# Two transformer blocks on one core: attention taken in pairs of heads, which alternate between halves of the array

**Profile.** One profiled execution on the slowest core, in us unless ns is written; L12 is line 12 of the kernel. 1 busy time (PEld: TensorE's weight loads), 2 busy tenths in 40 slices (PEclk: granted clock), 3 DMA queues, 4 the chain that ended last, 5 costly groups with the idle time before them and its releaser, 6 DMA issues.

```text
span 1273.6 us, 16633 instructions
## 1 busy us (share of the span) xinstructions
PE 1245.7 (98%) x5568; PEld 1005.8 (79%) x5568; DVE 626.7 (49%) x856; ACT 504.1 (40%) x728; POOL 552.7 (43%) x311
## 2 busy tenths in 40 slices
PE   7899999999999999999999999999999999999997
PEld 5677778888888888888777777788888888888876
DVE  6598655432133313375475522256577336632654
ACT  5244534543123222254454444444455224422444
POOL 5283123444444344455322355555345534444441
PEclk9999999999999999999999999999999999999999
DMA  6742113332333233234211223343233333333211
GB/s 187 96 130 90 34 34 100 99 98 79 105 98 99 83 116 95 67 103 116 83 34 42 59 68 88 91 132 116 83 99 99 100 99 99 99 99 96 78 57 67
DMA packets 219505, 115.14 MB, mean 90 GB/s; under 512 B 4195, under 2 KB 217921, under 8 KB 219457
## 3 DMA queue, kind: packets, MB, share of 16 engines
q1 hardware_dynamic: 219441, 114.50, 31.6%
q10 hardware_dynamic: 16, 0.00, 0.0%
HBM read 112.39 MB, written 2.10 MB: 90 GB/s over the span
## 4 chain that ended last, share of the span: by engine, by line
issue 42%; PE 32%; POOL 19%; DMA 2%; SPq 2%; DVE 1%; ACT 1%; POOLq 1%; DVEq 0%; ACTq 0%
PE ps L1153 32%; POOL w_lo L463 19%; DMA w_stage<-in_w_in 2%; SPq L429 1%; POOL mid L456 0%; DVE h_lo L788 0%; SPq L375 0%; POOLq L519 0%; ACT w_hi L543 0%; POOLq L461 0%; DVE xT L807 0%; DVE mid L1140 0%; ACT h_hi L569 0%; DVE mid L1009 0%; PE ps L1421 0%
## 5 line engine op out<-in xcount | busy, mean ns | idle before, releaser
L463 POOL TENSOR_TENSOR w_lo<-w_stage,w_hi 128x1024 fp32r<-128x1024 f32 x218 | 534.5, 2462 | 694.6 <-ACT w_hi L543 694.5
L1153 PE MATMUL ps<-h_hi,w_hi 128*128 128x512 f32 x1104 | 437.9, 397 | 3.2 <-DVE h_lo L788 1.9
L1153 PE MATMUL ps<-h_hi,w_lo 128*128 128x512 f32 x1104 | 430.2, 390 | 0.0
L1153 PE MATMUL ps<-h_lo,w_hi 128*128 128x512 f32 x1104 | 430.1, 390 | 0.0
L543 ACT ACTIVATE w_hi<-w_stage 128x1024 fp32r<-128x1024 f32 x218 | 227.0, 1056 | 365.6 <-PE ps L1153 356.6
L1153 PEld LDWEIGHTS ps<-h_hi,w_hi 128*128 128x128 f32 x1104 | 207.5, 188 | 57.4 <-issue 12.4
L1153 PEld LDWEIGHTS ps<-h_lo,w_hi 128*128 128x128 f32 x1104 | 207.6, 188 | 43.9 <-issue 2.2
L1153 PEld LDWEIGHTS ps<-h_hi,w_lo 128*128 128x128 f32 x1104 | 207.4, 188 | 43.4
L1153 PE MATMUL ps<-g_hi,w_hi 128*128 128x512 f32 x544 | 212.1, 390 | 4.8 <-DVE g_lo L1074 2.9
L1153 PE MATMUL ps<-g_lo,w_hi 128*128 128x512 f32 x544 | 211.7, 389 | 0.0
L1153 PE MATMUL ps<-g_hi,w_lo 128*128 128x512 f32 x544 | 211.7, 389 | 0.0
(11 more groups left out here) (141 smaller groups left out, 751.8 us busy)
## 6 DMA issues: line engine op xcount, KB each, us to landing
w_stage<-in_w_up SPq DMA_DIRECT2D x66, 512.0 KB, 3.8
w_stage<-in_w_in SPq DMA_DIRECT2D x50, 512.0 KB, 3.9
w_stage<-in_w_down SPq DMA_DIRECT2D x32, 512.0 KB, 3.6
w_stage<-in_w_gate SPq DMA_DIRECT2D x22, 512.0 KB, 3.8
w_stage<-in_w_out SPq DMA_DIRECT2D x16, 512.0 KB, 3.5
w_stage<-in_w_down SPq DMA_DIRECT2D x16, 384.0 KB, 3.0
mid<-in_x SPq DMA_DIRECT2D x8, 256.0 KB, 6.2
w_stage<-in_w_attn_branch SPq DMA_DIRECT2D x8, 256.0 KB, 2.7
```

Source lines behind the costliest of these rows:

```text
L463: pool.tensor_tensor(w_lo[:, s, c], w_stage[:, s, c], low_of(w_hi[:, s, c]), ALU.subtract).then_inc(w_lo_ready, 1)
L1153: ins = pe.matmul(bank(par if banks is None else banks, m), a, b, start=first and i == 0, stop=last and i == 2)
```

**Old kernel.**

- runs: 1278.41 us median of 3 (1275.68 to 1279.85)
- profiled execution: span 1273.6 us from first to last instruction; its time around the span is not listed apart
- TensorE busy: 1245.7 us, 98%
- VectorE, ScalarE, GpSimd busy: 626.7 us (49%), 504.1 us (40%), 552.7 us (43%)
- stretch of units, first block: 104 to 170 us
- stretch of units, second block: 619 to 714 us

**Computes.**

```python
def first_block(x, ...):
    h = rms_norm(x, norm1_g)
    q, k, v, u = split(h @ w_in)              # 8 heads of 64; u: 512 wide
    q, k = rms_norm(q, q_norm_g), rms_norm(k, k_norm_g)
    a = neighbourhood_attention(q, k, v, rpb) # 8 rows x 64 columns of tokens; each sees all rows, 16 columns
    p = multiscale_pool(u, w_pool, pool_scale)
    x = x + concat([a, p]) @ w_out
    h2 = rms_norm(x, norm2_g)
    return x + (silu(h2 @ w_gate) * (h2 @ w_up)) @ w_down

def second_block(x, ...):
    xn = rms_norm(x, mix_norm)
    q, k, v, cb, cc, cx, ga, gc = split(xn @ w_in + b_in)
    attn = sliding_window_attention(q, k, v, sinks)   # 8 heads, 2 key heads, window 128, a sink per head
    conv = cb * causal_depthwise_conv(cc * cx, conv_w)
    merged = sigmoid(ga) * (attn @ w_attn) + sigmoid(gc) * (conv @ w_conv)
    h = x + merged @ w_out
    ...                                               # a gated FFN with a convolution of three taps
    return rms_norm(h, final_norm)
```

**Patch.** TensorE's program for attention is written in pairs of units. `unit1` and `unit2` are renumbered, so that units 2p and 2p+1 are an even and an odd head on the same two query blocks. `score_pair` issues the scores of both heads in turns: head A's matmul for the first query block (rows 0 to 63, bank 4), head B's (rows 64 to 127, bank 5), then both for the second block. `value_pair` does the same with the values: each matmul of head A (columns 0 to 63, lower half of bank 7's partitions) is followed by the same one of head B (columns 64 to 127, upper half). The loops step by two. The order in a pair is now, first block: scores of u and u+1, projections and pool matmul of turn u, values of u-4 and u-3, transposes of u-2, projections and pool matmul of turn u+1, transposes of u-1. Second block: scores of u and u+1, values of u-4 and u-3, transposes of u-2, projections of turn u, transposes of u-1, projections of turn u+1. Scores of a pair wait for `scores_read` of all units before it, values for `pt_ready` of both of theirs. VectorE and ScalarE keep their programs; one index of ScalarE's sink follows the new numbering.

```diff
         def unit1(u):
-            return u // 2, ((3, 0) if u % 2 == 0 else (1, 2))
+            return 2 * (u // 4) + u % 2, ((3, 0), (1, 2))[u // 2 % 2]
         def unit2(u):
-            return u // 2, ((0, 1) if u % 2 == 0 else (2, 3))
+            return 2 * (u // 4) + u % 2, ((0, 1), (2, 3))[u // 2 % 2]
...
+            def score_pair(u, unit, queries, keys):
+                for i in range(2):
+                    for e in range(2):
+                        h, bs = unit((u + e) % UNITS)
+                        r = slice(HD * e, HD * e + HD)
+                        b = bs[i]
+                        ins = pe.matmul(ps[:, 4 + e, i * 256:(i + 1) * 256], queries(r, h, b), keys(r, h, b),
+                                        start=True, stop=True)
+                        if i == 1:
+                            ins.then_inc(scores_done, 1)
+            def value_pair(u, unit, pt, value, keys):
-                pe.wait_ge(pt_ready, u + 1)
+                pe.wait_ge(pt_ready, u + 2)
                 if u % 4 == 0 and u:
                     pe.wait_ge(heads_ready, u // 4)
-                rows = slice(HD * (h % 2), HD * (h % 2) + HD)
+                bs = unit(u % UNITS)[1]
                 for i, b in enumerate(bs):
                     seen = [(s, j) for s, j in enumerate(keys(b)) if j >= 0]
                     for s, j in seen:
+                        for e in range(2):
+                            h = unit((u + e) % UNITS)[0]
+                            ins = pe.matmul(ps[HD * e:HD * e + HD, 7, b * P:(b + 1) * P], value(h, j),
+                                            pt[:, e, (2 * i + s) * P:(2 * i + s + 1) * P],
+                                            start=(s, j) == seen[0], stop=(s, j) == seen[-1])
+                            if (i, s) == (1, seen[-1][0]):
+                                ins.then_inc(pv_done, 1)
...
-            for u in range(SPAN):
+            for u in range(0, SPAN + 1, 2):
...
                 if u < UNITS:
+                    if u:
+                        pe.wait_ge(scores_read, u)
+                    score_pair(u, unit1, lambda r, h, b: q1[r, h // 2, b * P:(b + 1) * P], keys_of1)
                 if u:
                     beside_unit(BESIDE1[u])
...
+                pool_matmul(u)
+                if u >= 4:
+                    value_pair(u - 4, unit1, pt1, lambda h, j: v1[:, j, h * HD:(h + 1) * HD], keys1)
                 if 2 <= u < UNITS + 2:
                     turn_probs(u - 2, p1)
-                if u >= LAG:
-                    values(u - LAG, *unit1(u - LAG), pt1, lambda h, j: v1[:, j, h * HD:(h + 1) * HD], keys1)
+                if u + 1 < SPAN:
+                    beside_unit(BESIDE1[u + 1])
+                    pool_matmul(u + 1)
+                if 2 <= u < UNITS + 2:
+                    turn_probs(u - 1, p1)
...
+            for u in range(0, SPAN + 1, 2):
                 g = UNITS + u
                 if u < UNITS:
+                    pe.wait_ge(scores_read, g)
+                    score_pair(g, unit2, lambda r, h, b: q2[r, h // 2, b * P:(b + 1) * P], keys_of2)
...
+                if u >= 4:
+                    value_pair(g - 4, unit2, pt2, ...)
                 if 2 <= u < UNITS + 2:
                     turn_probs(g - 2, p2)
-                if u >= LAG:
-                    values(g - LAG, *unit2(u - LAG), pt2, ...)
                 beside_unit(BESIDE2[u])
+                if 2 <= u < UNITS + 2:
+                    turn_probs(g - 1, p2)
+                beside_unit(BESIDE2[u + 1])
```

More of the change, by code:

```diff
@@ L281, in ffn_plan @@
             return plan
-        LAG = 3
-        SPAN = UNITS + LAG
+        SPAN = UNITS + 3
         def beside(first, count, units):
@@ L715, in _ @@
                     act.activation(exp_sink[:, g % 2, :], neg_max[:, g % 2, :], ACT.Exp,
-                                   bias=sink[:, u // 2:u // 2 + 1]).then_inc(sink_done, 1)
+                                   bias=sink[:, unit2(u)[0]:unit2(u)[0] + 1]).then_inc(sink_done, 1)
                 if 2 <= u < UNITS + 2:
@@ L1262, in turn_probs @@
                 ins.then_inc(probs_turned, 1)
-            def values(u, h, bs, pt, value, keys):
-                pe.wait_ge(pt_ready, u + 1)
+            def score_pair(u, unit, queries, keys):
[10 more added lines that the diff above has]
+                pe.wait_ge(pt_ready, u + 2)
                 if u % 4 == 0 and u:
                     pe.wait_ge(heads_ready, u // 4)
-                rows = slice(HD * (h % 2), HD * (h % 2) + HD)
+                bs = unit(u % UNITS)[1]
                 for i, b in enumerate(bs):
@@ L1283, in beside_unit, with keys_of1, pool_matmul @@
                         step(n % 2, [m], kk, H, kk == 0, kk == KC - 1)
-            for u in range(SPAN):
+            def keys_of1(r, h, b):
+                keys = by_chunk(k1[r, h // 2, :])
+                return keys[:, b - 1:b + 1] if b else keys[:, 0:4:3]
+            def pool_matmul(u):
+                if u in POOL_AT:
+                    g = POOL_AT[u]
+                    pe.wait_ge(pool_in, g + 1)
+                    pe.matmul(ps[:, g, :], w_pool_sb[:, g, :], u_pad[:, g % 2, PAD:PAD + T], start=True,
+                              stop=True).then_inc(pool_mm, 1)
+            for u in range(0, SPAN + 1, 2):
                 if u == 0:
@@ L1305, in _ @@
                     pe.wait_ge(pool_w_landed, 16)
[L1306 to L1310, removed]
+                pool_matmul(u)
+                if u == 2:
+                    pe.wait_ge(v_ready, 4)
+                if u >= 4:
+                    value_pair(u - 4, unit1, pt1, lambda h, j: v1[:, j, h * HD:(h + 1) * HD], keys1)
                 if 2 <= u < UNITS + 2:
-                    if u == 2:
-                        pe.wait_ge(v_ready, 4)
                     turn_probs(u - 2, p1)
-                if u >= LAG:
-                    values(u - LAG, *unit1(u - LAG), pt1, lambda h, j: v1[:, j, h * HD:(h + 1) * HD], keys1)
+                if u + 1 < SPAN:
[3 more added lines that the diff above has]
+                    turn_probs(u - 1, p1)
             def panels(n0, pairs, operands, order=None, first=0):
@@ L1364, in _, with keys_of2 @@
             pe.wait_ge(k2_ready, 1)
-            for u in range(SPAN):
+            def keys_of2(r, h, b):
+                keys = k2[r, 0 if h // 4 == h % 2 else 1, :]
+                return keys[:, (b - 1) * P:(b + 1) * P] if b else twice(keys[:, 0:P])
+            for u in range(0, SPAN + 1, 2):
                 g = UNITS + u
                 if u < UNITS:
[L1368 to L1377, removed]
+                    pe.wait_ge(scores_read, g)
+                    score_pair(g, unit2, lambda r, h, b: q2[r, h // 2, b * P:(b + 1) * P], keys_of2)
+                if u == 2:
+                    pe.wait_ge(v_ready, 5)
+                if u >= 4:
+                    value_pair(g - 4, unit2, pt2, lambda h, j: v2[:, j, h // 4 * HD:(h // 4 + 1) * HD],
+                               lambda b: (b - 1, b))
                 if 2 <= u < UNITS + 2:
-                    if u == 2:
-                        pe.wait_ge(v_ready, 5)
                     turn_probs(g - 2, p2)
-                if u >= LAG:
-                    values(g - LAG, *unit2(u - LAG), pt2,
-                           lambda h, j: v2[:, j, h // 4 * HD:(h // 4 + 1) * HD], lambda b: (b - 1, b))
                 beside_unit(BESIDE2[u])
+                if 2 <= u < UNITS + 2:
+                    turn_probs(g - 1, p2)
+                beside_unit(BESIDE2[u + 1])
             def branches(n):
```

**After the run.** The edit saved 2.2% of the run time.

The changed kernel takes 1250.36 us (median of 4 runs, 1249.58 to 1250.83), the kernel before 1278.88 (4 runs, 1275.68 to 1279.85): a ratio of 0.9781, interval 0.9767 to 0.9796, 28.5 us less by the medians. The forecast was 1253, its own range 1248 to 1257.

What follows compares the result with a forecast made beforehand. TensorE's order of work was taken to bound both attention stretches, with VectorE next in block 1. Savings of 17.2 (block 2) and 9.7 (block 1) less 1.1 for waits gave 25.8 us: 1253 us, range 1247 to 1270 (own range 1248 to 1257).

Steps and rivals of the forecast that it cites:

- 1, forms: Both attention blocks: fewer changes of matmul form (array shape) on TensorE; 6.8 us saved in block 2.
- 2 and 3, the halves: Scores alternating row halves, values column halves, overlap at crossings: 5.2 us saved by each in block 2.
- as passes stay in order, only the pairs at crossings overlap: Block 2 scores: eight passes take five steps, 1.075 us in place of 1.72, saving 0.645 a pair.
- B: Halves overlap only in part: crossings save less, or rows overlap and columns do not; 1260 or 1261 us; chance 0.28.
- C: Passes in different halves run one after another, only form changes are saved: 9.6 us in all, 1269 us; chance 0.18.
- D: Array drains at each crossing between halves, costing 24.5 us against 9.6 saved: 1293 us, slower; chance 0.12.
- 4, block 1: First attention block: larger of TensorE's need and VectorE's work per pair, 8.8 us less, plus tail 0.9: 9.7 us.
- The tail: End of block 1: VectorE's chain stays, the pool matmul no longer waits behind values; 0.9 us less.
- 5, waits: Scores waiting for VectorE, values for ScalarE's copies: mostly hidden; one late handover allowed, 1.1 us.
- the outcome "same": Whole kernel: no difference that can be told, about 0.3% (3.8 us); chance 0.06 in all.

**Why the prediction was right, step by step.**

- **1, forms: right.** 6.8 us forecast for block 2; 6.7 measured alone.
- **2 and 3, the halves: right in the main, too small.** Forecast 5.2 + 5.2 = 10.4 us in block 2; measured 88.04 - 75.69 = 12.4. The step that failed reads "as passes stay in order, only the pairs at crossings overlap". A matmul of two passes does not hold up the other half's: two instructions run side by side with both passes each. By that the terms are 8 x 4 x 0.215 = 6.9 for the scores and 4 x (8 + 6) x 0.109 = 6.1 for the values, 13.0. Rivals B, C and D fall by the same rows: eight score passes take 1.06 us, and sixteen value passes, which all use the same rows of the array, 1.03. The rule of the Trainium skill ("TensorE: Matmul & The Clock Gate", Part 3, "What overlaps and what doesn't"), that a load overlaps a running matmul only in another row group, would leave the column halves no gain; the 1.03 us does not agree with it.
- **4, block 1: total near, its parts not.** The pairs: 45.3 forecast, 45.7 measured. TensorE needs less than I put (four and eight steps, not five and nine), VectorE more: 46.5 us in the stretch before, 49.6 after, 3.0 of it as its scaling falls into GpSimd's instructions. So pair 2 is VectorE's as well, beside the forecast's 0, 4 and 6. I had carried VectorE's busy times over as if they were fixed. The tail was forecast 0.9 shorter and is 0.8 longer. I followed VectorE's chain through it and took it as what sets the end; the values behind it wait for ScalarE's copy, and the clock falls. The first read of the stretch comes 0.5 later as well (1.71 us behind the start, 1.17 before). In all 7.0 of the 9.7.
- **5, waits: right for block 2, too small for block 1.** Block 2 has 0.2 us without TensorE work, as forecast. In block 1 TensorE waits 9.2 us: 3.4 for VectorE's reads, which the pairs' count holds already, 4.9 for copies, in place of the 1.1 allowed.
- **The sum.** 17.2 + 9.7 - 1.1 = 25.8 forecast; 19.1 + 7.0 = 26.1 measured, less the 1.5 of the half clock ahead. That it agrees so well is luck: two errors of some 2 us cancel (block 2 by 1.9 too small, block 1 with its 1.1 by 1.6 too large). The 28.5 us of the medians hold 3.7 more than the two spans, from where the profiled executions lie among their runs; no step of the sum forecast that.
- **C's price** of 1269 failed as it stood (1278.8), because the forms' gain was eaten by a late read and the half clock around it. The prediction named the case (handovers late by more than 5 us) and gave the outcome "same" 0.05 of C's 0.18.

**What to carry to other kernels.**

If one head's matmul leaves half of the array's rows or columns empty, alternate it with another head's in the other half: here both then cost the time of one (eight score passes 1.06 us, 1.92 with both heads in the same half), and an alternation by four passes was fine enough. Before a faster TensorE is counted at its full worth, work out for each stretch who is next, and look there for idle time in TensorE: a wait cost its own length and, in several of these traces, a stretch of half clock behind it (3.4 us behind the tail's waits of 0.78 and 1.62, 6.8 behind one of 3.34; behind the 2.04 of pair 0 none in the changed kernel and 3.4 with block 1 changed alone). Independent matmuls put into the tail's gaps took the half clock and the longest wait away.

**What was not expected of the hardware.**

- Passes in opposite halves start within 0.01 us of each other, although the program issues one matmul, of two passes, behind the other.
- How far ahead the other half is taken up has a limit: four passes behind four overlap in full (1.07 us for eight scores), eight behind eight do not (1.52 in place of 1.03 for sixteen values).
- VectorE's scaling lasts 0.35 us by itself and 2.19 when it starts just behind a GpSimd instruction of 2.37: moving VectorE's work in time changes its busy time.
- GpSimd's low parts in four pieces cost 695 us in place of 535 over the whole kernel.
